# Six small changes to the waits and the last tile of a hybrid decoder layer on eight cores

**Profiler page.** One profiled execution on the slowest core, in us unless ns is written; L12 is line 12 of the kernel. 1 busy time (PEld: TensorE's weight loads), 2 busy tenths in 40 slices (PEclk: granted clock), 3 DMA queues, 4 the chain that ended last, 5 costly groups with the idle time before them and its releaser, 6 DMA issues.

```text
span 1922.4 us, 32412 instructions; the slowest of 8 cores (1916.2 to 1922.4 us)
## 1 busy us (share of the span) xinstructions
PE 1853.3 (96%) x11802; PEld 1052.3 (55%) x11802; DVE 619.9 (32%) x1588; ACT 563.9 (29%) x948; POOL 279.0 (15%) x355
## 2 busy tenths in 40 slices
PE   4999999999999999999999999999999999999998
PEld 2444465585585576564445555555444444444687
DVE  5330014555554555663113222333011111111225
ACT  4321215655655655553211111000110000111013
POOL 1101102212212212221111111111111111111200
PEclk9999999999999999999999999999999999999999
DMA  9926634324324324457656565665656565656973
GB/s 221 219 42 73 69 40 49 42 43 49 42 43 49 42 43 49 64 67 89 85 67 87 66 85 70 78 76 69 85 66 86 68 82 72 80 74 97 237 105 154
DMA packets 250552, 155.02 MB, mean 81 GB/s; under 512 B 44960, under 2 KB 242976, under 8 KB 247200
## 3 DMA queue, kind: packets, MB, share of 16 engines
q0 software_dynamic: 235760, 109.58, 48.0%
q1 hardware_dynamic: 14640, 43.38, 7.4%
HBM read 253.92 MB, written 8.59 MB: 137 GB/s over the span
## 4 chain that ended last, share of the span: by engine, by line
PE 93%; DVE 2%; issue 2%; DMA 1%; ACT 1%; POOL 1%; SPq 0%; DVEq 0%; ACTq 0%; POOLq 0%
PE psum L398 92%; PE psum L409 1%; DMA sb_R<-xctx 1%; DVE sb_hT L815 1%; DMA sb_keep<-sel 0%; DVE sb_KV L1016 0%; POOL sb_pan L1120 0%; ACT sb_pT L728 0%; DVE sb_R L806 0%; POOL sb_pT L1129 0%; ACT sb_oc L707 0%; POOL sb_ex L1137 0%; SPq L1184 0%; DVE sb_pT L971 0%; DVE sb_KV L981 0%
## 5 line engine op out<-in xcount | busy, mean ns | idle before, releaser
L398 PE MATMUL psum<-sb_hT,sb_pan 128*128 128x512 bf16 (+2 forms) x4096 | 877.5, 364 | 10.4 <-DVE sb_hT L815 7.6
L398 PEld LDWEIGHTS psum<-sb_hT,sb_pan 128*128 128x128 bf16 x4096 | 399.4, 98 | 400.6 <-issue 18.8
L398 PE MATMUL psum<-sb_hT,sb_KV 128*128 128x512 bf16 (+2 forms) x2048 | 407.8, 360 | 0.0
L398 PE MATMUL psum<-sb_R,sb_KV 128*128 128x512 bf16 (+1 forms) x1328 | 319.8, 349 | 3.1 <-ACT sb_pT L728 1.2
L398 PEld LDWEIGHTS psum<-sb_hT,sb_KV 128*128 128x128 bf16 x2048 | 199.9, 98 | 200.9
L648 ACT ACTIVATE sb_KV<-psum,sb_cA 128x512 f32<-128x512 f32 (+2 forms) x144 | 92.5, 642 | 689.6 <-PE psum L398 689.5
L728 ACT ACTIVATE sb_pT<-psum 128x512 bf16<-128x512 f32 x392 | 233.7, 597 | 206.3 <-PE psum L398 204.6
L1120 POOL DMA_DIRECT2D sb_pan<-w_in x116 | 102.0, 886 | 556.7 <-PE psum L398 521.5
L398 PE MATMUL psum<-sb_KV,sb_pT 128*128 128x129 bf16 x1728 | 169.9, 221 | 7.7 <-DVE sb_pT L971 4.7
L398 PEld LDWEIGHTS psum<-sb_KV,sb_pT 128*128 128x128 bf16 x1728 | 131.4, 98 | 72.3 <-issue 15.5
L398 PEld LDWEIGHTS psum<-sb_R,sb_KV 128*128 128x128 bf16 x1328 | 129.9, 98 | 71.9 <-issue 5.2
(11 more groups left out here) (101 smaller groups left out, 1030.6 us busy)
## 6 DMA issues: line engine op xcount, KB each, us to landing
sb_pan<-w_in POOLq DMA_DIRECT2D x82, 512.0 KB, 8.6
sb_KV<-w_in POOLq DMA_DIRECT2D x54, 512.0 KB, 8.5
sb_R<-xctx SPq DMA_DIRECT2D x8, 1024.0 KB, 9.0
sb_KV<-xctx SPq DMA_DIRECT2D x8, 1024.0 KB, 14.5
sb_pan<-w_in POOLq DMA_DIRECT2D x32, 256.0 KB, 8.7
sb_pan<-p_conv POOLq DMA_DIRECT2D x16, 512.0 KB, 8.2
sb_KV<-p_attn POOLq DMA_DIRECT2D x16, 512.0 KB, 8.2
sb_hT<-xctx SPq DMA_DIRECT2D x8, 1024.0 KB, 14.6
```

Of the source, the lines that this page charges most:

```text
L398: return pe.matmul(out, lhsT=lhsT, rhs=rhs, start=start, stop=stop, skip_group_check=True)
```

**Old kernel.**

| what | before |
|---|---|
| time, median of 3 (range) | 1923.01 us (1922.28 to 1923.3) |
| the profiled execution's own time | 1923.97 us |
| its span, slowest core (core 2) | 1922.4 us |
| spans of the 8 cores | 1916.2 to 1922.4 us |
| mean granted TensorE clock, by core | 0.992 to 0.994 |
| TensorE busy | 1853.3 us (96%) |
| VectorE, ScalarE, GpSimd busy | 619.9, 563.9, 279.0 us |

**Task.**

```python
def hybrid_layer(x, norm_g, w_in, b_in, ...):
    hn = rmsnorm(x, norm_g)
    proj = hn @ w_in + b_in
    (q, kc, vc, ks, vs, kw, vw, g_nsa, z_attn,
     u, c_c, c_b, z_conv, g_merge) = jnp.split(proj, cuts, axis=-1)
    ...
    kcb = compress_blocks(kv(kc), pe_k, w1_k, w2_k)
    vcb = compress_blocks(kv(vc), pe_v, w1_v, w2_v)
    o_cmp, p_cmp = compressed_attention(q, kcb, vcb)
    idx = select_blocks(p_cmp, S)
    o_sel = selected_attention(q, kv(ks), kv(vs), idx)
    o_win = window_attention(q, kv(kw), kv(vw))
    gb = jax.nn.sigmoid(g_nsa).reshape(B, S, 3, G, h, 1)
    o_attn = (gb[:, :, 0] * o_cmp + gb[:, :, 1] * o_sel + gb[:, :, 2] * o_win).reshape(B, S, ATTN_WIDTH)
    y_attn = (o_attn * jax.nn.silu(z_attn)) @ p_attn
    y_conv = (short_conv(u, c_b, c_c, conv_w, conv_b) * jax.nn.silu(z_conv)) @ p_conv
    gm = jax.nn.sigmoid(g_merge).reshape(B, S, N_BRANCHES, D)
    y = gm[:, :, 0] * y_attn + gm[:, :, 1] * y_conv
    return x + y @ w_o

def reference(x, ..., final_g):
    for l in range(DEPTH):
        x = hybrid_layer(x, ...)
    return rmsnorm(x, final_g)
```

**Modification.** Six edits, none of which changes a matmul:

- the identity matrix for the transposes is made by GpSimd (a memset and a select) and is no longer loaded by a DMA;
- waits that TensorE made ahead of a whole stage stand at the chunk that reads the data (compression, start of attention, `pc`, `pa`, the last two parts of `wo`); the first compressed score is issued after two value chunks, and the first two scores ahead of the last two;
- the gate sums go to eight rows of one tile, and one sigmoid serves all eight tiles;
- in a unit of attention the transposed result of the unit before (`o`) and, for units that select nothing, the compressed values come later;
- the second and third tap of the convolution run in two halves each;
- the last token tile is normed in three sums (1024, 768 and 256 columns), is multiplied by the final gain ahead of the scale, is scaled by VectorE and ScalarE, and is stored in four pieces.

```diff
+LAST_SUMS = (3, 0, 1024), (6, 1024, 1792), (7, 1792, 2048)
...
         def cmp_values_at(u, j):
-            return u < 31 and j == ((2 if n_items[u] == 8 else 3) if selects(u + 1) else n_items[u] - 3)
+            return u < 31 and j == ((2 if n_items[u] == 8 else 3) if selects(u + 1) else n_items[u] - 2)
 
         def results_at(u, j):
-            return u > 0 and j == (3 if n_items[u] <= 8 else 4)
+            return u > 0 and j == {4: 3, 8: 5}.get(n_items[u], 6)
...
             def compress(seg, src, bank, pe_off):
                 lo = index[seg, 0, 0]
-                pe.wait_ge(s_ea, ea_at[lo])
+                pe.wait_ge(s_ea, ea_at[index["kc" if seg == "w1k" else "vc", 3, 3]])
...
-            pe.wait_ge(d_id, 16)
+            pe.wait_ge(s_id, 2)
...
-            pe.wait_ge(s_ea, ea_at[index["kw", 0, 3]])
-            pe.wait_ge(s_ed, ed_at[index["gn", 15, 0]])
-            pe.wait_ge(d_cB, 16)
-            pe.wait_ge(s_halo, 1)
-            cmp_scores(0)
             for tt in range(16):
+                if tt == 2:
+                    pe.wait_ge(s_ea, ea_at[index["kw", 0, 3]])
+                    cmp_scores(0)
                 if tt == 8:
                     cmp_values(0, "c0", (0, 1, 2))
                     cmp_values(0, "c1", (3,))
+                if tt >= 14:
+                    score(tt - 14)
                 token_chunk(index["vv", tt, 0], position)
-            score(0)
-            score(1)
+            pe.wait_ge(s_halo, 1)
             pe.wait_ge(s_ed, ed_at[index["vv", 15, 0]])
...
-            pe.wait_ge(s_cv, cv_n)
-            pe.wait_ge(s_za, 32)
             for i in of_seg("gm0", "gm1", "pc", "pa"):
+                if i == index["pc", 0, 0]:
+                    pe.wait_ge(s_cv, cv_n)
+                if i == index["pa", 0, 0]:
+                    pe.wait_ge(s_za, 32)
...
-            pe.wait_ge(s_my, 32)
             for i in of_seg("wo"):
-                token_chunk(i, lambda qt, kc: yT[:, kc, qt * 128:(qt + 1) * 128])
+                rows = lambda qt, kc: yT[:, kc, qt * 128:(qt + 1) * 128]
+                if i == index["wo", 0, 0]:
+                    pe.wait_ge(s_my, 28)
+                    token_chunk(i, rows, 0, 14)
+                    pe.wait_ge(s_my, 32)
+                    token_chunk(i, rows, 14, 16)
+                else:
+                    token_chunk(i, rows)
...
-            for i in of_seg("gn"):
-                act.wait_ge(s_ed, ed_at[i])
-                act.activation(out=gsig[:, chunks[i].tile // 2, :], in_=gtmp[:], func=AF.Sigmoid).then_inc(s_gs, 1)
+            act.wait_ge(s_ed, ed_at[index["gn", 15, 0]])
+            act.activation(out=gsig[:], in_=gsig[:], func=AF.Sigmoid).then_inc(s_gs, 1)
...
+            for n, (ci, lo, hi) in enumerate(LAST_SUMS):
+                f = 28 + 2 * n
+                act.wait_ge(s_ed, ed_at[index["wo", 7, ci]])
+                act.wait_ge(s_fsq, f)
+                act.activation(out=wk[:, 0:hi - lo], in_=resid[:, 7, lo:hi], func=AF.Square,
+                               accum_out=stat[:, 48 + n:49 + n]).then_inc(s_fsq, 1)
+                act.wait_ge(s_fsq, f + 1)
+                last = n == len(LAST_SUMS) - 1
+                act.activation(out=stat[:, 63:64] if last else stat[:, 51 + n:52 + n], in_=stat[:, 48 + n:49 + n],
+                               func=AF.Sqrt if last else AF.Identity, scale=1.0 / D,
+                               bias=stat[:, 50 + n:51 + n] if n else EPS).then_inc(s_fsq, 1)
+            act.wait_ge(s_frs, 8)
+            act.wait_ge(s_lg, 2)
+            act.activation(out=resid[:, 7, 1024:1792], in_=resid[:, 7, 1024:1792], func=AF.Identity,
+                           scale=stat[:, 47:48]).then_inc(s_ls, 1)
...
             for n, i in enumerate(of_seg("gn")):
                 dve.wait_ge(s_mm, mm_at[i])
-                if n:
-                    dve.wait_ge(s_gs, n)
-                dve.tensor_tensor(out=gtmp[:], in0=psb[chunks[i].bank][:, 0:48], in1=cA[:, CA_BGN:CA_BGN + 48],
+                dve.tensor_tensor(out=gsig[:, n, :], in0=psb[chunks[i].bank][:, 0:48], in1=cA[:, CA_BGN:CA_BGN + 48],
                                   op=ALU.add).then_inc(s_ed, 1)
...
                 else:
-                    dve.scalar_tensor_tensor(out=yv, in0=uv[:, :, k - 1:k + 127], scalar=cw(k - 1), in1=yv,
-                                             op0=ALU.mult, op1=ALU.add).then_inc(s_cv, 1)
+                    tap, half = k // 2, slice(k % 2 * 4, k % 2 * 4 + 4)
+                    dve.scalar_tensor_tensor(out=yv[:, half, :], in0=uv[:, half, tap:tap + 128], scalar=cw(tap),
+                                             in1=yv[:, half, :], op0=ALU.mult, op1=ALU.add).then_inc(s_cv, 1)
...
-            scaled(7)
+                if c.tile == 7 and c.ci >= 6:
+                    for n, (ci, lo, hi) in enumerate(LAST_SUMS):
+                        if ci == 3 and c.ci == 6 or ci == c.ci:
+                            dve.wait_ge(s_ed, ed_at[index["wo", 7, ci]])
+                            if ci < 7:
+                                dve.wait_ge(s_fsq, 29 + 2 * n)
+                            dve.tensor_tensor(out=resid[:, 7, lo:hi] if ci < 7 else wk[:, 1024:1280],
+                                              in0=resid[:, 7, lo:hi], in1=fgb[:, lo:hi], op=ALU.mult).then_inc(s_lg, 1)
+            dve.wait_ge(s_fsq, 34)
+            dve.reciprocal(out=stat[:, 47:48], in_=stat[:, 63:64]).then_inc(s_frs, 1)
+            dve.wait_ge(s_frs, 8)
+            for lo in (0, 512):
+                dve.tensor_scalar(out=resid[:, 7, lo:lo + 512], in0=resid[:, 7, lo:lo + 512], scalar1=stat[:, 47:48],
+                                  scalar2=None, op0=ALU.mult).then_inc(s_fsc, 1)
+            dve.wait_ge(s_lg, 3)
+            dve.tensor_scalar(out=resid[:, 7, 1792:2048], in0=wk[:, 1024:1280], scalar1=stat[:, 47:48], scalar2=None,
+                              op0=ALU.mult).then_inc(s_fsc, 1)
 
         def pool_program(pool):
-            pool.dma_start(out=ident, in_=cBd[:, CB_ID:CB_ID + 128]).then_inc(d_id, 16)
+            pool.memset(ident[:], 1.0).then_inc(s_id, 1)
+            pool.wait_ge(s_id, 1)
+            pool.affine_select(out=ident[:], in_=ident[:], pattern=[[1, 128]], compare_op=ALU.is_equal, fill=0.0,
+                               base=0, channel_multiplier=-1).then_inc(s_id, 1)
...
-            for qt in range(8):
+            for qt in range(7):
                 for half in range(2):
                     sp.wait_ge(s_fsc, 2 * qt + half + 1)
...
+            for n, lo, hi in ((15, 0, 512), (16, 512, 1024), (None, 1024, 1792), (17, 1792, 2048)):
+                if n:
+                    sp.wait_ge(s_fsc, n)
+                else:
+                    sp.wait_ge(s_ls, 1)
+                sp.dma_start(out=outd[896:1024, lo:hi], in_=resid[:, 7, lo:hi]).then_inc(d_out, 16)
+            sp.wait_ge(d_out, 288)
```

More of the change, by code:

```diff
@@ L41 @@
 CA_N = CA_BGN + 48
-CB_ID = 0
-CB_AGG = 128
-CB_N = CB_AGG + 32
 PASS = 2.0 ** 127
+LAST_SUMS = (3, 0, 1024), (6, 1024, 1792), (7, 1792, 2048)
 PANEL_EX, PANEL_POST, PANEL_LAST = 2, 4, 6
@@ L190, in build_program @@
     cAd = dt_in("cA", [128, CA_N])
-    cBd = dt_in("cB", [128, CB_N])
+    cBd = dt_in("cB", [128, 32])
     cCd = dt_in("cC", [128, 512])
@@ L212, in build_program @@
         cA = T("cA", [128, CA_N], F32)
-        cB = T("cB", [128, CB_N], BF16)
+        cB = T("cB", [128, 32], BF16)
+        ident = T("ident", [128, 128], BF16)
         cC = T("cC", [128, 512], BF16)
@@ L221, in build_program @@
         gsig = T("gsig", [128, 8, 48], F32)
-        gtmp = T("gtmp", [128, 48], F32)
+        gtmp = T("gtmp", [128, 2], F32)
         stat = T("stat", [128, 64], F32)
@@ L269, in build_program @@
         pan += [woR3[:, 0, :, :], woR3[:, 1, :, :], woR3[:, 2, :, :]]
-        ident = cB[:, CB_ID:CB_ID + 128]
         F1e4 = cC[:, 0:256].rearrange("p (q j) -> p q j", q=8)
@@ L274, in build_program @@
         d_x = [sem("d_x%d" % i) for i in range(4)]
-        d_id = sem("d_id")
         d_cA, d_cB, d_cC, d_bv, d_w2, d_pe = (sem("d_" + n) for n in ("cA", "cB", "cC", "bv", "w2", "pe"))
@@ L281, in build_program @@
         d_res = [sem("d_res%d" % q) for q in range(8)]
-        s_sq, s_rms, s_rstd, s_xn, s_tr, s_hn, s_init, s_halo = (
-            sem("s_" + n) for n in ("sq", "rms", "rstd", "xn", "tr", "hn", "init", "halo"))
+        s_sq, s_rms, s_rstd, s_xn, s_tr, s_hn, s_init, s_halo, s_id = (
+            sem("s_" + n) for n in ("sq", "rms", "rstd", "xn", "tr", "hn", "init", "halo", "id"))
         s_mm, s_ea, s_ed = sem("s_mm"), sem("s_ea"), sem("s_ed")
@@ L293, in build_program @@
         s_fsq, s_frs, s_fsc = sem("s_fsq"), sem("s_frs"), sem("s_fsc")
+        s_lg, s_ls = sem("s_lg"), sem("s_ls")
         order = [8 * a + 2 * c + b for a in range(2) for b in range(2) for c in range(4)]
@@ L365, in build_program @@
         conv_from = [it for it, (u, j) in enumerate(items) for i in filled(u, j) if chunks[i].seg == "cc" and chunks[i].ci == 2]
```

(38 more changed lines are left out.)

**Outcome.** Run time went down by 1.1%.

| what | before | after |
|---|---|---|
| time, median (executions) | 1922.8 us (5) | 1903.0 us (3: 1902.4, 1903.0, 1903.7) |
| ratio, 95% interval | | 0.9894 (0.988 to 0.9908) |
| spans of the 8 cores, profiled execution | 1916.2 to 1922.4 us | 1897.0 to 1901.2 us |
| median of the cores' spans | 1918.2 us | 1898.9 us |
| mean granted TensorE clock, by core | 0.992 to 0.994 | 0.995 to 0.996 |

The gain is 19.8 us by the medians and 20.4 us by the ratio (0.0106 of 1922.8), where 14 were forecast; the ratio puts the time at 1902.4 us, just under the low end of the range.

A forecast was written before the change was run, and what follows sets the result against it. TensorE, busy for 96% of the span, was taken to bound the kernel; its removable waits and the tail summed to about 19.5 us, cut to 14 for returning waits, giving 1909 us, range 1903 to 1916.

The forecast's parts named there:

- the last tile: At the end: a last square of 256 columns and a gainless scale split between two engines win 2 us of 4.95.
- The identity: At the start: making the identity on GpSimd wins some 0.5 us at most, as the second token tile lands at 13.4 us.
- the listed waits taken for the whole price: Whole kernel: only TensorE's idle time, waits of about a microsecond each, and the tail can be won, together about 19.5 us.
- The deduction: Whole kernel: some waits will return behind the next releaser, so 14 us is taken of about 19.5.
- its three terms: Attention units: later compressed values about 3 us, later turned results 2.5 us, halved taps 1.5 us; 7.0 in all.
- the start of attention: Gate waits (1.8 us) and last key's evacuation (1.3) vanish; scores ahead of the last value chunks hide exp and cut, about 2.
- Turning the results later: Attention units: should end most of the eleven waits for a copy, 2.5 of 3.9 us.
- The waits ahead of `gm0` (for the products with `za`) and of `wo`: Before these stages: the wait for `za` (2.1 us) and most of that ahead of `wo` (2.0) should vanish.
- The compression's wait: Ahead of the compression: TensorE's wait of 1.0 us should vanish.
- The compressed values: Attention units: computing them one item later should end three of four waits for GpSimd's cut, about 3 us.
- The halved taps: Attention units: convolution taps in halves may save 1.5 of the 4.7 us that the masks cost.
- The strongest way to a slower end: Attention: later results hold two banks against next scores, 0.6 us in 31 units, costing 19 us, for 1932 us; slower 0.02.

**Why the prediction was right in direction and too small.**

**The main cause.** The kernel became 19.8 us faster (1922.8 to 1903.0 us) because TensorE, which bounds it, stops less often for other engines, and was granted half of its clock in no stretch behind such a stop any more; no single edit carries the gain. Each part put back alone into the changed kernel lengthens the median of the cores' spans (1898.9 us): the waits ahead of the stages with the sigmoid for each gate tile by 9.5 us, the results turned early by 5.7, the compressed values one item earlier by 3.1, the convolution taps in one piece by 1.5, the old last tile by 0.6. That is 20.4 us against 19.3 between the two kernels, so the parts nearly add. Executions of the changed kernel differ by 0.5 us in this median, so the 0.6 of the last tile is not clear of noise. The identity, not put back, has at most the 0.7 us by which the start became shorter.

**The step that failed: the listed waits taken for the whole price.** The forecast said that, with TensorE busy for 96% of the span, what can be won is its idle time. It added up the waits that the trace lists (with the identity and the last tile about 19.5 us) and took 5.5 off, as waits would come back behind the next releaser. Shorter stops, the part of a stop that a matmul's record covers, and the clock were put at nothing. The deduction itself was about right: from the first projection matmul to the last but one sum of `wo` the listed waits fell by 10.9 us, where the forecast without the identity and the last tile leaves 11.5, and on the core that was slowest after, some 4 us came back behind the exp, a convolution piece, a weight panel and the evacuation of values. But the time between these two points became 18.5 us shorter, so 7.6 us were won where no wait is listed. That the sum before the deduction is so near the measured 19.8 us is luck: the attention stage gave 9.3 us where its three terms had 7.0, the start of attention 3.9 of 5.1, the last tile at most 0.4 of 2.

**What the sum had not counted: stops that no wait shows.** Turning the results later was priced at 2.5 us, from a list in which the waits for the copy of compressed values have 3.9 us in eleven places. It is worth 5 to 6 us: putting it back alone lengthens the attention stage by 6.0 us, of which those waits are 2.8. On one core, 14 of the 32 units stopped for 0.2 us between a score and the transposes of the result (0.41 to 0.47 us from start to start, where an unhindered one takes 0.216). A matmul's record lasts 0.38 us, so the first 0.16 us of any stop behind it count as busy. The time from the scores to the transposes, over 32 results, fell from 14.96 to 9.92 us. In the attention stage of one core the same 4477 matmuls took 8.7 us less, of which only 3.8 were idle time. What released the short stops, the profile does not name. This mechanism was missing from the prediction.

**Also not counted: the clock.** Before, TensorE was granted half of its clock (1.2 instead of 2.4 GHz) in 2 to 4 stretches of 3.4 us on each core between the first 60 us and the tail, each within some 2 us behind a wait of 1.07 to 1.96 us; after, in none. Dense matmuls lose up to 1.8 us to one: on the core that had one at the start of `wo`, the two stages it touched were 0.9 us longer each than on the others. In the attention stage, where TensorE would partly wait anyway, one costs less in places: in the kernel before, with TensorE's wait for GpSimd's cut filled by matmuls that nobody reads, both stretches went and the stage was 1.4 us shorter, 0.7 us for each; cores with and without a stretch differ by 0.6 to 1.7 us for each in other kernels. The core with four stretches was the slowest one (1922.4 us; the cores with two had 1916.2 to 1918.9), so the slowest core gains more than the waits alone. The Trainium skill, page "TensorE: Matmul & The Clock Gate", section "Part 1: The HAM clock gate (the "warmup" mystery)", names two states of the array's clock, 1.2 and 2.4 GHz. The records here agree, as they hold 0.5 and 1.0 and nothing between.

**The terms that about held.** The waits ahead of `gm0` (for the products with `za`) and of `wo`, forecast at 4.1 us: 4.0. The compression's wait, forecast at 1.0 us, is gone and came back as 1.0 us when put back, though its stage changed by more, 1.6 us shorter and 1.8 longer; what the rest is stays open. The compressed values, forecast at 3 us: 2.7 us of the stage. The halved taps, forecast at 1.5 us: 1.3. The start of attention with the gates and the last key, forecast at 5.1 us in all: 3.9, as 0.5 us stayed as a wait at the gates and 0.8 us came back as one for the evacuation of the last values. The identity, at most 0.5 us: 0.7 at the start, where the second tile's load still ends the wait (11.3 us, from 2.0 us on); another kernel with the loaded identity had 29.2 us there instead of 29.7, so this is hardly clear of noise.

**The last tile, mis-sized.** Forecast at 2 us, it is worth at most 0.4. The 2 us are there, 2.98 instead of 4.95 us from the last sum to the end of scaling. But the multiplications by the gain, 2.23 us of VectorE, keep the last sum waiting for 0.75 us, and from the end of scaling to the end it takes 1.1 us more, with four stores issued in a row instead of two. With the old last tile put back alone, the time from the last but one sum to the end was 0.4 us longer, that is all.

**The strongest way to a slower end** was that the later results hold the two banks against the next scores, 0.6 us in each unit. It did not come: the attention stage became 9.3 us shorter, and 6.0 us longer with the results turned early again. Three new waits of 0.45 us for the exp stand ahead of the compressed scores where the group changes; they stay with the results turned early and go with the compressed values one item earlier, so the results are not their cause.

**What to carry to other kernels.**

Where TensorE bounds a kernel, price a stop by the distance between the starts of two matmuls and not by the idle rows: a stop shorter than what a matmul's record outlasts its pace (here 0.16 us) is counted as busy, and one that recurs in each unit adds up unseen. Look at the granted clock behind each wait of a microsecond, on every core, since it may cost as much again. Work moved ahead of the last result must fit into time in which its engine would be idle, or it delays that result.

**What was not expected of the hardware.**

The same waits are not followed by the same clock on all cores. With the compressed values one item earlier, cores 0 and 5 waited alike for the cut (4.5 us in four places), and core 5 had two half-clock stretches behind it and core 0 none; with the waits ahead of the stages put back, four of eight had one behind the gates and three one near 1346 us. The wait of 2.0 us ahead of `gm0` was followed by no stretch on any of the eight cores before, and by one on seven of eight when nothing but the wait for the cut had been filled; after the change, a wait of 1.6 us for a convolution piece near 759 us was followed by none on any core. When it comes is thus not settled by the program alone, and a kernel with several waits of a microsecond or two has cores that differ by some us (1916.2 to 1922.4 before, 1906.2 to 1911.4 with the waits put back). What decides it was not tried.
